# Routed experts in an order ranked on the chip, in a two-layer mixer and mixture-of-experts step

## The edit

After the block counts, VectorE ranks the experts: experts 0 and 1 stay first, since their weights are loaded before the routing is known; the other 14 are ranked by their number of blocks (ties by index), the heavier seven descending in every second place, the lighter seven in the places between. `starts` follows the new places. A second set of operations sorts the block counts and the expert numbers by place into `nsubi` and a new table `ordi`. SyncE reads `ordi` into a register before each group of six loads to find whose weights come next. TensorE starts with the counts of the first two experts and waits for `routed` before the second, ScalarE waits for `routed` before its loop.

```diff
-    c["below"] = np.broadcast_to((i[None, :E] < i[:E, None]).astype(float).reshape(1, -1), (P, E * E))
+    e = np.arange(E)
+    c["tie"] = np.broadcast_to(np.where(e < 2, 20000.0 - 10000.0 * e, -e), (P, E))
+    c["turn"] = np.broadcast_to(np.where(e < 2, 2.0 * e, e + 2.0), (P, E))
+    c["eid"] = np.broadcast_to(e, (P, E))
...
-                        sp.dma_start(slot(s), exp_v[u // UQ][bass.ds(l * E + e, 1), u % UQ]
+                        sp.dma_start(slot(s), exp_v[u // UQ][bass.ds(e + l * E, 1), u % UQ]
...
+                def turn_of(place):
+                    return sp.value_load(ordi[0:1, bass.ds(place, 1)], min_val=0, max_val=E - 1)
+
                 with sp.Fori(0, E // PERIOD - 1) as i:
                     for step in (1, 2, 3):
                         count_blocks(i * PERIOD + (step - 1), step - 1)
-                        unit_load(i * PERIOD + step, step % PERIOD, range(HALF, 2 * HALF))
-                        unit_load(i * PERIOD + (step + 1), (step + 1) % PERIOD, range(0, HALF))
+                        unit_load(turn_of(i * PERIOD + step), step % PERIOD, range(HALF, 2 * HALF))
+                        unit_load(turn_of(i * PERIOD + (step + 1)), (step + 1) % PERIOD, range(0, HALF))
...
                 def expert(e, b, before):
+                    if b == 1:
+                        pe.wait_ge(routed, l + 1)
...
+                act.wait_ge(routed, l + 1)
                 with act.Fori(0, E) as e:
...
-                before = mixed[:, 0:E * E].rearrange("p (e s) -> p e s", e=E)
-                tt(before, bc(nsubs, E), C("below").rearrange("p (e s) -> p e s", e=E), ALU.mult)
-                ch.link(v.tensor_reduce(starts, before, AX.X, ALU.add))
+                key, rank, late, place = rt[:, 11, E:2 * E], rt[:, 14, 2 * E:3 * E], rt[:, 12, E:2 * E], rt[:, 12, 2 * E:3 * E]
+                grid = mixed.rearrange("p (e s) -> p e s", e=E)
+                ch.link(v.scalar_tensor_tensor(key, nsubs, 64.0, C("tie"), ALU.mult, ALU.add))
+                tt(grid, bc(key, E), bl(key, E), ALU.is_gt)
+                ch.link(v.tensor_reduce(rank, grid, AX.X, ALU.add))
+                ch.link(v.tensor_scalar(late, rank, 8.5, -13.0, ALU.is_gt, ALU.mult))
+                ch.link(v.scalar_tensor_tensor(place, rank, 2.0, late, ALU.mult, ALU.add))
+                tt(grid, bc(place, E), bl(place, E), ALU.is_lt)
+                tt(grid, grid, bc(nsubs, E), ALU.mult)
+                ch.link(v.tensor_reduce(starts, grid, AX.X, ALU.add))
...
-                v.tensor_copy(nsubi[:, 0:E], nsubs).then_inc(V.route_ready, 1)
+                v.tensor_copy(nsubi[:, 0:2], nsubs[:, 0:2]).then_inc(V.route_ready, 1)
+                tt(grid, bc(place, E), bl(C("turn"), E), ALU.is_equal)
+                pick = picked.rearrange("p (e s) -> p e s", e=E)
+                tt(pick, grid, bc(nsubs, E), ALU.mult)
+                v.tensor_tensor(grid, grid, bc(C("eid"), E), ALU.mult).then_inc(V.dchain, 1)
+                ch.n += 1
+                v.tensor_reduce(key, pick, AX.X, ALU.add)
+                dve.wait_ge(V.dchain, ch.n)
+                ch.link(v.tensor_reduce(rank, grid, AX.X, ALU.add))
+                v.tensor_copy(nsubi[:, 2:E], key[:, 2:E])
+                v.tensor_copy(ordi[:, :], rank).then_inc(V.route_ready, 1)
...
-                dve.wait_ge(V.route_ready, 3)
+                dve.wait_ge(V.route_ready, 4)
                 dve.sem_inc(routed, 1)
                 dve.sem_inc(V.hT_kept, 1)
```

More of the change, by code:

```diff
@@ L49 @@
 CONST = [("ident", 128), ("tri", 128), ("ones", 128), ("fold", 2 * NC), ("eps", 1), ("decay", 4 * 128), ("sdecay", 4 * NS),
-         ("cos", T), ("sin", T), ("qdec", 4 * (P + NS)), ("kdec", 12), ("smask", B), ("thr", E * (MAXSUB - 1)), ("below", E * E), ("iota", BLK), ("prow", 1), ("gone", NG),
+         ("cos", T), ("sin", T), ("qdec", 4 * (P + NS)), ("kdec", 12), ("smask", B), ("thr", E * (MAXSUB - 1)), ("tie", E), ("turn", E), ("eid", E), ("iota", BLK), ("prow", 1), ("gone", NG),
          ("ekey", E), ("gkey", GROUPS)]
@@ L152, in hybrid_step_kernel @@
         prow = sb("prow", [P, 1])[:, :]
-        nsubi = sb("nsubi", [P, E + 1], i32)
+        nsubi = sb("nsubi", [P, E], i32)
+        ordi = sb("ordi", [P, E], i32)
         rtmp = sb("rtmp", [P, KC, NS])
@@ L245, in hybrid_step_kernel @@
         selT = qflat[:, 2 * T:3 * T]
-        mixed = selT[:, 0:E * E]
+        mixed, picked = selT[:, 0:E * E], qflat[:, 0:E * E]
         rflat = rtmp[:, :, :].rearrange("p k s -> p (k s)")
@@ L432, in _ @@
                         count_blocks(i * PERIOD + (step - 1), step - 1)
-                        unit_load(i * PERIOD + step, step % PERIOD, range(HALF, 2 * HALF))
-                        unit_load(i * PERIOD + (step + 1), (step + 1) % PERIOD, range(0, HALF))
[L435 to L439, removed]
+                        unit_load(turn_of(i * PERIOD + step), step % PERIOD, range(HALF, 2 * HALF))
+                        unit_load(turn_of(i * PERIOD + (step + 1)), (step + 1) % PERIOD, range(0, HALF))
+                for k in range(E - PERIOD, E):
+                    count_blocks(k - 1, (k - 1) % PERIOD)
+                    unit_load(turn_of(k), k % PERIOD, range(HALF, 2 * HALF))
+                    if k < E - 1:
+                        unit_load(turn_of(k + 1), (k + 1) % PERIOD, range(0, HALF))
                 count_blocks(E - 1, 0)
```

## The computation

```python
def grouped_moe(h, w_router, b_router, w_gate, w_up, w_down):
    logits = h.astype(jnp.float32) @ w_router.astype(jnp.float32) + b_router.astype(jnp.float32)
    probs = jax.nn.softmax(logits, axis=-1)
    pg = probs.reshape(N, N_GROUPS, EXPERTS_PER_GROUP)
    group_score = lax.top_k(pg, TOP_K)[0].sum(-1)
    g_sel = jnp.argmax(group_score, axis=-1)
    ...
    wts, local = lax.top_k(cand, TOP_K)
    wts = wts / jnp.sum(wts, axis=-1, keepdims=True)
    e_idx = g_sel[:, None] * EXPERTS_PER_GROUP + local
    ...
    def block_ffn(args):
        xb, e = args
        return (jax.nn.silu(xb @ w_gate[e]) * (xb @ w_up[e])) @ w_down[e]
    ...
    return jnp.zeros((N + 1, D), h.dtype).at[slot_tok].add(ys)[:N]
```

## Baseline

| | |
|---|---|
| Time before, median of 3 runs | 1390.15 us (1388.26 to 1390.67) |
| The profiled execution's own time | 1383.98 us |
| Its span in the profile | 1382.2 us |
| TensorE matmul busy | 1227.2 us, 89% of the span |
| VectorE busy | 542.2 us, 39% |
| ScalarE busy | 256.7 us, 19% |
| Moved by DMA | 502.35 MB, mean 363 GB/s |
| Chain that ended last | PE 66%, DMA 15%, SyncE's queue 11%, ACT 4% |

### Its profile

The page is one execution under the profiler, slowest core; times in us unless marked ns, Lnnn a source line. Parts: engine busy times, 40 slices in busy tenths (PEclk is TensorE's granted clock), DMA queues, the critical chain, the costliest instruction groups (busy, mean ns, idle before and its releaser), DMA issues.

```text
span 1382.2 us, 35488 instructions
## 1 busy us (share of the span) xinstructions
PE 1227.2 (89%) x14594; PEld 767.0 (55%) x14595; DVE 542.2 (39%) x1341; ACT 256.7 (19%) x486; POOL 92.4 (7%) x142
## 2 busy tenths in 40 slices
PE   6999998977799889999789999899989799999866
PEld 3777665633356455655357766466545455555423
DVE  3598756211123222232138976642212122222213
ACT  2201313110111112111131023212111112111102
POOL 0082010000000000000002610100000000000000
PEclk9999999987899999999899999989989899999978
DMA  9953879999999997999998357889999999999994
GB/s 343 372 211 121 354 278 418 420 420 421 422 421 421 422 422 309 364 378 421 422 385 336 122 198 310 327 334 419 422 422 422 422 422 422 421 406 379 422 421 168
DMA packets 82403, 502.35 MB, mean 363 GB/s; under 512 B 8617, under 2 KB 8937, under 8 KB 33056
## 3 DMA queue, kind: packets, MB, share of 16 engines
q1 hardware_dynamic: 78383, 490.61, 87.2%
q0 software_dynamic: 3312, 10.23, 2.2%
q10 hardware_dynamic: 657, 0.83, 0.2%
HBM read 495.47 MB, written 7.00 MB: 364 GB/s over the span
## 4 chain that ended last, share of the span: by engine, by line
PE 66%; DMA 15%; SPq 11%; ACT 4%; issue 2%; DVE 2%; PEldq 0%; ACTq 0%; DVEq 0%; PEld 0%
PE ps L466 64%; SPq L407 10%; DMA ring<-in_w_exp_down 4%; DMA arena<-in_w_exp_up 4%; DMA ring<-in_w_exp_up 4%; ACT arena L928 3%; PE ps L469 3%; DMA ring<-in_w_mod 2%; DMA arena<-in_w_exp_gate 1%; SPq L356 1%; DVE stat L1132 0%; SPq L412 0%; ACT L928 0%; ACT big L928 0%; DVE hT L1201 0%
## 5 line engine op out<-in xcount | busy, mean ns | idle before, releaser
L466 PE MATMUL ps<-ring,arena 128*32 128x256 f32 x6592 | 407.5, 397 | 50.4 <-DMA ring<-in_w_exp_up 19.9
L466 PEld LDWEIGHTS ps<-ring,arena 128*32 128x32 f32 x6592 | 211.9, 113 | 222.0 <-DMA ring<-in_w_exp_up 38.5
L928 ACT ACTIVATE arena<-ps 128x256 f32<-128x256 f32 (+3 forms) x306 | 122.8, 412 | 996.6 <-PE ps L466 909.7
L466 PE MATMUL ps<-hT,ring 128*128 128x288 f32 x1024 | 254.6, 409 | 6.1 <-ACT hT L928 3.8
L466 PEld LDWEIGHTS ps<-hT,ring 128*128 128x128 f32 x1024 | 194.2, 191 | 64.8 <-issue 9.2
L466 PE MATMUL ps<-arena 128*32 128x256 f32 (+1 forms) x2448 | 164.4, 394 | 29.0 <-DMA arena<-in_w_exp_gate 18.0
L466 PEld LDWEIGHTS ps<-arena 128*32 128x32 f32 (+1 forms) x2448 | 87.1, 117 | 94.7 <-issue 24.5
L1548 DVE TENSOR_TENSOR arena<-ps,arena 128x256 f32<-128x256 f32 x52 | 22.1, 424 | 282.0 <-ACT arena L928 282.0
L1230 DVE SCALAR_TENSOR_TENSOR arena<-arena,wcT 128x256 f32<-128x256 f32 x240 | 123.6, 577 | 1.6
L1551 DVE TENSOR_TENSOR arena<-ps,arena 128x256 f32<-128x256 f32 x52 | 22.1, 425 | 191.1 <-PE ps L466 191.1
L466 PE MATMUL ps<-arena,rtmp 128*32 128x256 f32 (+1 forms) x972 | 95.2, 402 | 0.8 <-DVE rtmp L1470 0.7
(11 more groups left out here) (193 smaller groups left out, 767.4 us busy)
## 6 DMA issues: line engine op xcount, KB each, us to landing
ring<-in_w_exp_up SPq DMA_DIRECT2D x88, 1024.0 KB, 23.0
ring<-in_w_exp_down SPq DMA_DIRECT2D x88, 1024.0 KB, 24.8
ring<-in_w_exp_gate SPq DMA_DIRECT2D x80, 1024.0 KB, 24.5
arena<-in_w_exp_gate SPq DMA_DIRECT2D x48, 1024.0 KB, 25.3
ring<-in_w_mod SPq DMA_DIRECT2D x44, 1024.0 KB, 11.7
ring<-in_w_in SPq DMA_DIRECT2D x24, 1024.0 KB, 21.8
arena<-in_w_exp_up SPq DMA_DIRECT2D x20, 1024.0 KB, 17.1
arena<-in_w_exp_down SPq DMA_DIRECT2D x20, 1024.0 KB, 20.1
```

Source lines behind the costliest of these rows:

```text
L466: return nc.tensor.matmul(out, lhsT, rhs, start=start, stop=stop, skip_group_check=True)
L928: return nc.scalar.activation(out, in_, f, **kw)
```

## A guess before measuring

While experts run, weight transfers at 29.9 us an expert set the pace. Order gains of 14.4 and 1.7 us, less ranking costs of 2.2 and 1.3 us, give -12.6 us: 1378 us, range 1368 to 1388.

## Timing with the edit

The kernel now needs 1.6% less time.

| | before | after |
|---|---|---|
| Median of 4 runs | 1390.41 us (1388.26 to 1391.46) | 1367.5 us (1365.59 to 1368.87) |
| Ratio, 95% interval | | 0.9836 (0.9819 to 0.9853) |
| Profiled execution, span | 1382.2 us | 1364.8 us |
| Second execution profiled, both kernels on one chip | 1388.5 us | 1367.7 us |

The kernel became 22.9 us faster. The first profile of before was a quick execution, 6 us under its median; a second one had a span of 1388.5 us, so the two first spans understate the gain.

What follows compares the result with a forecast made beforehand.

Steps and rivals of the forecast that it cites:

- Its mechanism: Expert stages: successive heavy experts fill the ring and the transfers stand still; alternating heavy and light leaves about 3 us a layer.
- The pace of the experts: Expert stages: weight transfers set the pace, 29.9 us an expert at 421 GB/s; about 478 us against TensorE's 400 us.
- The first layer's gain of 14.4 us: First layer's experts: of 17.4 us lost in slices below 421 GB/s, the new order leaves about 3 us.
- The second layer's gain of 1.7 us: Second layer's experts: of 4.7 us lost in slices below 421 GB/s, the new order leaves about 3 us.
- The cost of the ranking, 3.5 us: Both routings: some fifteen VectorE operations, about 4.5 us a layer, partly hidden; 2.2 us counts in the second, 1.3 in the first.
- the 1.3 us put down for it: First layer's routing: of the 2.2 us by which the ranking delays the first block, about 1.3 us counts.
- The strongest way to slower: Both layers: ranking fully exposed (+9), second layer's run 3 2 2 (+6.3), first keeps half its loss (-8.7): 1397 us; slower 0.07.

## Review

### Why the gain was larger than forecast

The forecast was 12.6 us less, 1378 us with a range from 1368 us; measured were 22.9 us less, 1367.5 us. Its mechanism was right. The step that failed is a term that it put at nothing: the change also makes a table of constants narrower, which moves the buffers behind it, and that alone was worth 7.0 us. A smaller miss is the size of the order's own gain.

The main cause of the gain is the order. With every operation of the change in place but the experts in the order 0 to 15, the kernel took 1388.3 us; with the alternating order 1367.5 us. The 20.8 us are transfers that no longer stand still. A ring of 18 slots holds one and a half experts; two experts of three blocks in succession keep their slots up to 47 us each, while an expert's weights need 30 us, so SyncE finds no free slot (in 530 to 600 us its loads waited 50.2 us for slots with the old order, 9.0 us with the new one). With the old order the transfers lost 18.4 us in 540 to 600 us (183, 357 and 342 GB/s where 424 is the level), with the new one 1.0 us in the whole first layer after the start (1.4 us in a second profile). A falling order, heavy ones together and light ones last, took 1400.1 us, so ranking as such or a light end does not help. During a heavy expert the transfers get 17 us ahead of TensorE (47 against 30 us), during a light one TensorE catches up 15 us (15 against 30 us). The ring has six slots beyond an expert's twelve, and six loads of 2.49 us are 15 us: by this estimate it holds about one such lead.

Point by point:

- **The pace of the experts: right.** Transfers at 30 us an expert set it. The Trainium skill (HBM Reference, Specifications (TRN2)) states that a core that streams alone gets about 425 GB/s, bounded by its 16 DMA engines; the traces agree, with 422 and 424 GB/s.
- **The first layer's gain of 14.4 us: too small.** The forecast took 17.4 us of standstill and left 3 us of it. There were 18.4 us, and 1.0 us was left; the stage fell from 475.7 us with the change's operations in the old order to 458.4 us in the new one, 17.3 us.
- **The second layer's gain of 1.7 us: right in kind.** The forecast took 4.7 us of standstill and left 3 us. The profile with the old order shows 7.4 us, that of the changed kernel 4.8 us; there only one expert has three blocks, so less is at stake than in the first layer. The order took its stage from 464.9 to 461.8 us in one profile, and 463.3 us in a second profile of the changed kernel.
- **The cost of the ranking, 3.5 us: somewhat too small.** The kernel before with the narrow table took 1383.3 us, and 1388.3 us with the ranking added and the order kept: 5.0 us (5.8 us when each is taken against the kernel before in its own comparison). In the second layer, where the transfers wait for the first block, that block's first product started 3.1 us later (2.2 us were forecast), and the stage grew by 3.6 us; in the first layer the stage was 475.8 us without and 475.7 us with the ranking, so there the delay cost nothing, and the 1.3 us put down for it were wrong.
- **The missing term, the larger part of the miss: the table of constants.** The forecast has no term for it. The table became 208 columns narrower, and the transfers run at 424 instead of 422 GB/s. The narrow table alone made the kernel before 7.0 us faster (1390.3 to 1383.3 us); the old width put back into the changed kernel made it 6.6 us slower (1374.1 us), at 422 GB/s. What became quicker are the loads into the four ring slots that lie behind the table: one every 2.43 us instead of 2.49 us, while loads into the other 14 slots take 2.485 us with either width. An execution has 88 loads into these four slots, so 0.06 us each makes about 5 us at most, an estimate; where the rest comes from is not shown.

The miss of 10.3 us is thus 7.0 us for the table and 4.7 us for the order (20.8 against 16.1 us), less 1.5 us for the ranking (5.0 against 3.5 us). The three measured terms, -7.0, +5.0 and -20.8 us, are steps along one chain of kernels from the one before to the changed one, so that their sum of -22.8 us agrees with the whole by construction; an independent check is only the old width put back, 6.6 against 7.0 us. The strongest way to slower that the forecast named, with the first layer keeping half its loss and a run of 3, 2 and 2 blocks standing still for 11 us in the second, did not come: that run cost about 5 us (256 GB/s in 990 to 1000 us and 401 in 1020 to 1040 us).

What stays open is why the place of a slot matters. It is the place in the core's own memory and not the smaller table in device memory, for only the slots behind the table gained. With the narrow table these four slots start at a multiple of 256 bytes; with the wide one they start 32 or 64 bytes past such a multiple, and the other 14 slots always 128 bytes. The Trainium skill (DMA: Bandwidth & Descriptors, How a descriptor splits into AXI transactions) states that the first transaction of a descriptor that does not start at a multiple of 256 bytes starts at the boundary below, and that the bytes fetched before the start still cost time. The traces agree in that the slots on a multiple were the quicker ones, but 32, 64 and 128 bytes past it cost the same, 2.485 to 2.491 us a load; no other place was tried, so neither the reason nor the step of 256 bytes is shown.

### What to carry to other kernels

Where transfers set the average pace but the work for each load varies, the order of the work decides whether a ring of fixed depth runs full: follow slot releases against the load's own time, and read the gain from the slices in which the moved bytes fall below their level. Setting a heavy item before a light one is what kept the ring moving here; sorting them all one way was worse than not sorting. A change that resizes a buffer moves the others too: compare the undisturbed transfer rate of the two traces, buffer by buffer, before the whole gain is put down to the edit's main idea.

### What had not been expected of the hardware

The rate of undisturbed transfers depended on the width of a table that has nothing to do with them: 422 GB/s with the wide and 424 GB/s with the narrow one, in kernels of either order. The difference sits in the loads whose destination the table's width moves: a load of 1024 KB into one of those four slots followed the last after 2.43 us with the narrow and after 2.49 us with the wide table, and the kernels differed by 6.6 to 7.0 us.
